# Delta head rewritten: gate rows by a broadcasting transfer, sample products in the chunk loop, projections in forty pieces

## The edit

Beta and the summed gate are packed, turned once, stored to DRAM, and each head reads them back with a transfer that repeats the two rows on 128 partitions (`bb`). The projections of the next head come in 40 pieces of two matmuls (`fill`), at other places. The samples' products with the old states are one series of eight matmuls for new values and outputs together, inside the chunk loop; the new sample states take two matmuls of 512 columns. Key turns move to the last level, history to the head's start, and the norm and gate of the output of head h - 1 to head h (`finish`). Convolutions are cut into halves among the levels. POOL scales the old sample states and spreads the samples' new values; it no longer writes `gb`.

```diff
 # transfers
+            def load_broadcast(h):
+                src = gate_bc[:, h, 0:NTOK].rearrange("(o a) n -> o a n", o=1).to_broadcast([P, 2, NTOK])
+                sp.dma_start(bb, src).then_inc(bb_in, 16)
...
+                if h + 1 < H:
+                    sp.wait_ge(kb_ready, h + 1)
+                    sp.wait_ge(eg_ready, h + 1)
+                    load_broadcast(h + 1)
                 if h + 2 <= H:
                     load_blocks(h + 2, 0, 5)
 # TensorE
-            def part(h, j):
+            def filler(h):
...
+                        for k in range(k0, k0 + 2):
+                            last = mm(banks[2 * (i % 2) + half][:, 0:HALF], wh[blk % RING][:, k, :],
+                                      xT[:, k, half * HALF:(half + 1) * HALF], start=(k == 0), stop=(k == KD - 1))
...
             def delta(h):
-                part(h + 1, 0)
-                part(h + 1, 1)
+                fill = filler(h + 1)
                 if h >= 1:
+                    pe.wait_ge(s_ready, h * (NCH + 1))
                     pe.wait_ge(sn_final, h)
-                    pe.wait_ge(rn_ready, 2 * h)
...
+                fill(1)
+                if h >= 1:
+                    pe.wait_ge(osq_ready, h)
+                sample_sums(0, 3 if h >= 1 else 2)
+                if h >= 1:
+                    output_sums()
+                fill(2)
+                pe.wait_ge(ln_ready, h + 1)
+                pe.wait_ge(v_act_ready, h + 1)
...
+                fill(5)
+                pe.wait_ge(kb_ready, h + 1)
...
-                for c in range(NCH):
-                    mm(b4[:, c * P:(c + 1) * P], gb[:, 0, c], ident[:, :], start=True, stop=True)
-                for c in range(NCH):
-                    mm(b5[:, c * P:(c + 1) * P], gb[:, 1, c], tri[:, :], start=True, stop=True)
-                mm(b6[:, 0:32], gb[0:32, 0, 4], ident[0:32, 0:32], start=True, stop=True)
-                mm(b6[:, 32:64], gb[0:32, 1, 4], tri_s[:, :], start=True, stop=True).then_inc(bc_banked, 1)
...
                 for lv in range(1, LEVELS):
...
                     last.then_inc(y_banked, 1)
+                    fill(1)
                     pe.wait_ge(y_saved, n)
...
+                        last.then_inc(tt_banked, 1)      # U Y now ahead of Y U
...
-                    part(h + 1, 10 + lv)
+                    fill(2 if lv in (3, 4) else 1)
...
+                fill(2)
                 pe.wait_ge(w_ready, h + 1)
                 for c in range(NCH):
...
+                    if c == 0:
+                        for bb_ in range(NB):
+                            last = mm(b6[0:64, P:2 * P], zw_flat[:, 68 * bb_:68 * bb_ + 64], Sb[:, bb_], start=(bb_ == 0), stop=(bb_ == NB - 1))
...
+                    elif c == 1:
...
+                        mm(b6[:, 0:32], o_s[0:32], ident[0:32, 0:32], start=False, stop=True).then_inc(os_banked, 1)
+                        fill(2)
+                    elif c == 2:
+                        pe.wait_ge(vn8_ready, h + 1)
+                        mm(b5[:, :], kdec[0:32, 4], vn8[0:32, 0:4], start=True, stop=True).then_inc(sn_banked, 1)
+                        fill(1)
+                    else:
+                        pe.wait_ge(sn_half, h + 1)
+                        mm(b5[:, :], kdec[0:32, 4], vn8[0:32, 4:8], start=True, stop=True).then_inc(sn_banked, 1)
+                        fill(1)
...
-                for bb in range(NB):
-                    last = mm(b6[:, bb * NT:bb * NT + NT], Sb[:, bb], qgT[:, S0 + bb * NT:S0 + bb * NT + NT],
-                              start=False, stop=(bb == NB - 1))
...
+                fill(8)
```

More of the change, by code:

```diff
@@ L226, in build @@
         eg = b(NTOK)
-        qgT = b(NTOK)
-        dec = b(NTILE, P)
+        qgT = b(NP_TOK)
+        dec = b(NCH, P)
+        dec_s = b(32)
         kbg = b(NTILE, P)
         kdec = b(NTILE, P)
-        kdec8 = b(NB, P)
+        vn8 = b(NB, P)
         vb = b(NTILE, P)
-        LT = b(NTILE, P)
-        AT = b(NTILE, P)
+        LT = b(NCH, P)
+        LT_s = b(32)
+        AT = b(NCH, P)
+        AT_s = b(32)
         MT = b(NCH, P)
-        T = b(NTILE, P)
-        U = b(NTILE, P)
-        Y = b(NTILE, P)
+        T = b(NCH, P)
+        T_s = b(32)
+        U = b(NCH, P)
+        U_s = b(32)
+        Y = b(NCH, P)
+        Y_s = b(32)
         nwT = b(NCH, P)
-        nw8 = b(NB * 36)
         vn = b(NTILE, P)
+        o_s = b(P)
         S = [b(P), b(P)]
@@ L567, in build @@
         conv_done = sem("conv_done")
-        zm_done = sem("zm_done")
+        ey_ready = sem("ey_ready")
+        qk_act_ready = sem("qk_act_ready")
+        v_act_ready = sem("v_act_ready")
+        sq_ready = sem("sq_ready")
+        osq_ready = sem("osq_ready")
+        ss_banked = sem("ss_banked")
+        oss_banked = sem("oss_banked")
+        ln_ready = sem("ln_ready")
+        rn_ready = sem("rn_ready")
+        ro_ready = sem("ro_ready")
+        diff_ready = sem("diff_ready")
+        dec_ready = sem("dec_ready")
+        eg_ready = sem("eg_ready")
+        v_banked = sem("v_banked")
+        vb_ready = sem("vb_ready")
+        kb_ready = sem("kb_ready")
+        q_ready = sem("q_ready")
+        kk_banked = sem("kk_banked")
+        pair_banked = sem("pair_banked")
+        qk_banked = sem("qk_banked")
+        lt_ready = sem("lt_ready")
+        u_ready = sem("u_ready")
+        at_ready = sem("at_ready")
+        qg_ready = sem("qg_ready")
         cg_ready = sem("cg_ready")
@@ L720, in _ @@
             mm, tr = nc.tensor.matmul, nc.tensor.transpose
+            b4, b5, b6, b7 = banks[4], banks[5], banks[6], banks[7]
             pe.wait_ge(ident_in, 16)
-            for t in (0, 1, 2, 3, 4):
+            for t in range(NTILE):
                 _, n = tok(t)
@@ L763, in gate_sums @@
                 gview = tk["gg"]
[L764 to L767, removed]
-            def part(h, j):
[L771 to L783, removed]
+                mm(b4[:, 0:32], tri[:, :], gview[:, 0:4, :], start=True, stop=True)
@@ new lines, in gate_sums, with gate_rows_turned, fill @@
+                mm(b4[:, 32:64], ones[:, :], gview[:, 0:4, :], start=True, stop=True)
+                mm(b4[0:NS_TOK, 64:72], tri_s[:, :], gview[0:NS_TOK, 4, :], start=True, stop=True)
+                mm(b4[0:NS_TOK, 72:80], same_s[:, :], gview[0:NS_TOK, 4, :], start=True, stop=True).then_inc(gcum_banked, 1)
+            def gate_rows_turned():
+                pe.wait_ge(pack_ready, 1)
+                tr(b5[0:80, 0:P], gpack, ident[:, :]).then_inc(rows_banked, 1)
+            def filler(h):
+                done = [0]
+                def fill(m):
+                    for e in range(done[0], done[0] + m):
+                        n, r = divmod(e, 8)
+                        half, k0 = r // 4, r % 4 * 2
+                        i = unit_of(h, n)
+                        blk = 5 * h + n
+                        if r == 0:
+                            pe.wait_ge(wh_in[blk % RING], landed_by(blk))
+                            if i >= 2:
+                                pe.wait_ge(pr_saved, i - 1)
+                        for k in range(k0, k0 + 2):
+                            last = mm(banks[2 * (i % 2) + half][:, 0:HALF], wh[blk % RING][:, k, :],
+                                      xT[:, k, half * HALF:(half + 1) * HALF], start=(k == 0), stop=(k == KD - 1))
+                        if r == 7:
+                            last.then_inc(pr_banked, 1)
+                    done[0] += m
+                return fill
@@ L795, in history, with sample_sums, output_sums @@
                 last.then_inc(pr_banked, 1)
+            def sample_sums(lo, hi):
+                for n in range(lo, hi):
+                    src = rn[:, 2, S0:] if n == 2 else sq[:, n, S0:]
+                    last = mm(b6[:, n * 32:n * 32 + 32], ones[:, :], src, start=True, stop=True)
+                last.then_inc(ss_banked, 1)
+            def output_sums():
+                mm(b7[:, :], ones[:, :], rn[:, 2, 0:S0], start=True, stop=True).then_inc(oss_banked, 1)
             def delta(h):
-                b4, b5, b6, b7 = banks[4], banks[5], banks[6], banks[7]
@@ new lines, in delta @@
+                mm(b5[:, :], ones[:, :], sq[:, 1, 0:S0], start=True, stop=True)
+                history(h + 1)
+                fill(1)
[7 more added lines that the diff above has]
+                pe.wait_ge(v_act_ready, h + 1)
+                for c in range(NCH):
+                    tr(b4[:, c * P:(c + 1) * P], act[:, 2, c * P:(c + 1) * P], ident[:, :])
@@ new lines, in delta @@
+                tr(b6[0:32, 2 * P:3 * P], act[:, 2, S0:], ident[:, :]).then_inc(v_banked, 1)
+                fill(5)
+                pe.wait_ge(kb_ready, h + 1)
+                for c in range(NCH):
+                    cs = slice(c * P, (c + 1) * P)
+                    last = mm(b5[:, cs], act[:, 1, cs], kbT[:, cs], start=True, stop=True)
+                last.then_inc(kk_banked, 1)
+                pe.wait_ge(vb_ready, h + 1)
+                pe.wait_ge(q_ready, h + 1)
```

(145 more changed lines are left out.)

447 lines of the change are left out of this document (229 added, 218 removed).

## What the kernel has to compute

```python
qkv = silu(conv(qkv))                       # kernel width 4, state carried for the samples
q = l2norm(q) * 128 ** -0.5;  k = l2norm(k)
beta = sigmoid(b);  g = -exp(A_log) * softplus(a + dt_bias)
# per token, for each head, as chunks of 128:
#   S = exp(g) * S;  S = S + k (beta * (v - k S));  o = q S
o = o * rsqrt(mean(o * o, -1) + RMS_EPS) * norm_w
o = o * silu(z)
```

## Baseline

| what | value |
|---|---|
| median of 3 runs | 2080.58 us (2072.28 to 2081.58) |
| the profiled execution, its own time | 2084.03 us |
| its span in the profile | 2082.2 us |
| PE busy | 1867.9 us (90%) |
| VectorE (DVE) busy | 798.2 us (38%) |
| ACT busy | 548.1 us (26%) |
| GpSimd (POOL) busy | 335.6 us (16%) |
| PE groups by far the largest in the heads: L780, the projections | 366.7 us, 1440 matmuls |

### Its profile

How to read it: one execution, slowest core, us unless ns; L and a number is a source line. 1 busy time by engine, 2 the same in 40 slices (tenths; PEclk the granted TensorE clock), 3 DMA queues, 4 the chain that set the end, 5 groups by cost and what they waited for, 6 DMA issues and landing times. The chain is left out here.

```text
span 2082.2 us, 27568 instructions
## 1 busy us (share of the span) xinstructions
PE 1867.9 (90%) x10610; PEld 1269.0 (61%) x10610; DVE 798.2 (38%) x1903; ACT 548.1 (26%) x1266; POOL 335.6 (16%) x365
## 2 busy tenths in 40 slices
PE   8998998999899998899988878898998888888988
PEld 6677777777777777678866655457443333343423
DVE  2034544344453431116588834246222222222116
ACT  2223132322313132125566724111111111111100
POOL 0010101011010100103155435000111111111111
PEclk9999999899999999898979999998999999999998
DMA  7141110112102121504310046632999999999946
GB/s 214 44 142 54 32 53 23 52 29 56 54 23 52 31 53 32 173 12 152 106 32 2 11 160 236 224 155 105 370 420 420 417 413 409 398 409 411 402 168 251
DMA packets 160418, 353.95 MB, mean 170 GB/s; under 512 B 36536, under 2 KB 114016, under 8 KB 134368
## 3 DMA queue, kind: packets, MB, share of 16 engines
q1 hardware_dynamic: 139936, 290.63, 37.8%
q0 software_dynamic: 19872, 60.31, 8.2%
q10 hardware_dynamic: 480, 1.25, 0.2%
HBM read 333.09 MB, written 35.27 MB: 177 GB/s over the span
## 5 line engine op out<-in xcount | busy, mean ns | idle before, releaser
L780 PE MATMUL bank<-xT,arena 128*128 128x272 f32 x1440 | 366.7, 406 | 0.6 <-ACT xT L961 0.6
L2587 PE MATMUL bank<-arena,kvt 128*64 128x512 f32 (+1 forms) x816 | 270.2, 639 | 41.7 <-issue 40.8
L780 PEld LDWEIGHTS bank<-xT,arena 128*128 128x128 f32 x1440 | 272.9, 197 | 53.3 <-issue 0.8
L2587 PEld LDWEIGHTS bank<-arena,kvt 128*64 128x64 f32 (+1 forms) x816 | 91.0, 154 | 183.3 <-issue 183.3
L1163 POOL TENSOR_TENSOR arena<-arena 128x512 f32<-128x512 f32 x48 | 52.4, 1092 | 624.3 <-DVE arena L1243 434.9
L2666 PE MATMUL bank<-arena,kvt 128*64 128x512 f32 (+1 forms) x408 | 128.1, 598 | 2.4 <-issue 2.0
L2983 DVE SCALAR_TENSOR_TENSOR kvt<-kvt,arena,bank 128x256 f32<-128x256 f32 x37 | 17.8, 481 | 279.7 <-ACT kvt L2773 279.7
L2587 PE MATMUL bank<-xT,kvt 128*64 128x512 f32 (+1 forms) x208 | 100.8, 641 | 15.0 <-issue 15.0
L2439 POOL DMA_INDIRECT hT<-x_rows,rows_i x37 | 37.6, 1017 | 391.8 <-DVE rows_i L2914 381.7
L2773 ACT ACTIVATE kvt<-bank 128x256 f32<-128x256 f32 x37 | 14.2, 384 | 317.5 <-PE bank L2587 317.5
L1490 PE MATMUL bank<-xT,arena 128*128 128x272 f32 x352 | 82.6, 398 | 7.6 <-PEq L157 7.6
(11 more groups left out here) (513 smaller groups left out, 3219.3 us busy)
## 6 DMA issues: line engine op xcount, KB each, us to landing
arena<-in_w_exp_gate SPq DMA_DIRECT2D x51, 1024.0 KB, 14.1
arena<-in_w_exp_up SPq DMA_DIRECT2D x51, 1024.0 KB, 27.2
arena<-in_w_exp_down SPq DMA_DIRECT2D x51, 1024.0 KB, 27.3
arena<-in_w_in SPq DMA_DIRECT2D x48, 512.0 KB, 4.2
kvt<-in_w_exp_down SPq DMA_DIRECT2D x13, 1024.0 KB
xT<-in_w_exp_gate SPq DMA_DIRECT2D x13, 1024.0 KB
xT<-in_w_exp_up SPq DMA_DIRECT2D x13, 1024.0 KB
arena<-y_rows SPq DMA_DIRECT2D x6, 1536.0 KB, 18.3
```

The lines of the kernel that those rows point to most:

```text
L780: last = mm(banks[2 * (i % 2) + half][:, 0:HALF], wh[blk % RING][:, k, :], xT[:, k, half * HALF:(half + 1) * HALF], start=(k == 0), stop=( ...
L2587: last = mm(banks[2 + 4 * (t % 2)][cols, :], xgT[:, k, cols], ewgu[i % EBUF][:, :, k], start=(k == 0), stop=(k == KD - 1))
```

## Timing with the edit

New time over old: 0.9381, so faster.

The kernel takes 1950.1 us (1948.96 to 1952.82, four runs) where the kernel before took 2081.08 us (the median with a fourth run): 131 us less, a ratio of 0.9381, 95% interval 0.9353 to 0.9409. The profiled execution took 1950.71 us, with a span of 1948.9 us.

The account below looks back on a forecast made before the run. TensorE was taken as the bound of the heads; 7.9 + 1.9 + 2.8 + 2.05 - 0.3 = 14.4 us per head, 115 us in eight heads, gave 1966 us; unsummed stalls less new waits made it 1958 us, between 1930 and 1996.

Parts of the forecast that it names:

- The six waits for the copy of Y: TensorE's wait for the copy of Y in a head's six levels, 4.2 us per head, to be filled with pieces.
- The wait for the normed keys: TensorE's wait for normed keys ahead of the broadcast matmuls, 2.15 us per head, to be filled with pieces.
- The wait ahead of the first chunk: TensorE's idle time before a head's first chunk, 1.0 us per head, to be filled with pieces.
- The dropped work: TensorE work leaving each head: broadcast matmuls 2.8 us, samples' separate output products 2.05 us, less about 0.3 us coming back.
- the 2.8 us for the broadcast products: Broadcast matmuls ahead of the key products leave TensorE, saving 2.8 us per head.
- The products of four columns: The samples' separate output products leave TensorE, saving 2.05 us per head.
- The 0.3 us that the forecast took off: TensorE work that comes back for adding the samples' outputs, about 0.3 us per head.
- The 1.9 us at the head's start: Sixteen projection matmuls there last 5.82 us against 3.91 elsewhere; read as awaiting the output norm, 1.9 us per head gained.
- The clock as a risk: A lower granted clock under a denser TensorE, 0.94 before, would eat only a part of the gain.
- The rival: Weights queue behind the broadcast transfer; TensorE waits some 16 us per head, about 2095 us; chance of any slower result 0.04.
- 7.9 us of idle time: All TensorE idle time in a 92 us head, counted as filled by the pieces, 7.9 us per head.
- stalls not summed: Smaller stalls before sample states and output sums add about 2 us per head; new waits, mainly at head's start, take about 1.

## Review

### Why the prediction was right, and where it was not

**The bound.** The forecast took TensorE as the bound of a head and priced the change by the idle time that it fills and the work that it drops. That held. From one head's sums of squares to the next head's the kernel after takes 74.4 us on average instead of 91.8. Over seven heads that is 121.5 us less, of which 52.1 us are TensorE's idle time (56.6 before, 4.5 after) and 69.4 us its busy time; of the latter at most 32 us come from the half clock, 64.9 us long before and absent after, and the other 37 us from dropped work and from what the waits cost without showing as idle time. The main cause of the 131 us is that TensorE now runs a head through almost without waiting, with less work, at full clock. Three parts of the change were undone, each alone and then together: 41.0 + 37.2 + 13.8 = 92.0 us apart, 93.3 us together, as parts of one busy engine's time add up.

**The waits.** The six waits for the copy of Y were forecast as 4.2 us per head. With the pieces moved back behind the levels the kernel took 1991.1 us instead of 1950.1, so they are worth 41.0 us or 5.1 us per head, the largest part found. The waits that came back are 33.5 us, 4.2 us per head, just as forecast; the other 7.5 us are not idle time in the records. The wait for the normed keys was forecast as 2.15 us per head. With most of the pieces taken from ahead of the key products TensorE waited 2.1 us there in each head, and the kernel took 1971.1 us, 21.0 us or 2.6 us per head more: the wait, less a wait of 0.44 us that went, and a clock that fell in five of eight heads. The wait ahead of the first chunk, forecast as 1.0 us, fell to 0.2 us per head and was not tried apart.

**The dropped work.** Forecast as 2.8 + 2.05 - 0.3 = 4.55 us per head. With products of that size put back as unread work the kernel took 1987.3 us, 37.2 us or 4.65 us per head more. The total is right, its make-up less so: the 2.8 us for the broadcast products were read from records that in part stood at half clock. Put back at full clock, the same number of products is 16.9 us in eight heads, 2.1 us each. The products of four columns are 16.4 us, 2.05 each, as forecast. The other 3.9 us can come from the clock, which fell again in five heads. The 0.3 us that the forecast took off was not tested.

**The 1.9 us at the head's start: the step that failed.** Sixteen projection products lasted 5.82 us at a head's start and 3.91 us elsewhere, and the forecast read this as a hidden wait for the output's norm. It was not a wait. The granted clock was 0.50 through the first 3.9 us of that row, which is worth the 1.9 us, and no wait for the norm stands among TensorE's waits of the kernel before. The true term is larger and lies elsewhere too: 70.8 us of the heads before were at half clock, none after. The heads before grew by 0.42 us for each us at half clock, an estimate of 30 us, where the forecast had 15. The norm itself was small: with it back in its own head the kernel took 1963.9 us, 13.8 us more, of which 11.7 us are TensorE waiting for the squares of the output.

**The clock as a risk.** The forecast said that a denser TensorE might be granted less clock. It went the other way: 0.94 in a head before, 1.00 after. The Trainium skill, page "TensorE: Matmul & The Clock Gate", section "What's actually happening", says that the clock follows how busy TensorE has lately been, so that activity releases it. The traces agree: 0.50 after thin products or idle stretches, 1.00 in dense work.

**A full clock alone did not help.** Two projection pieces moved into the tail of the kernel before kept the clock up there (half clock down from 70.8 to 27.4 us), and it still took 2089.4 us, a ratio of 1.0052 (1.0028 to 1.0077). TensorE then waited 12.7 us longer in eight heads, for the next keys, which end a chain over ScalarE and VectorE, and for copies in the chunks. That took back most of what the clock gave, an estimated 18 us. In the change sixteen small pieces stand between the last chunk and the key products, where the kernel before had the work of eight ahead of its wait for the keys. The change also joins the output's logarithm and exponential to those of the next keys, so that ScalarE loads two function tables per head instead of four; undoing that joining cost 13.8 us. What the number of pieces is worth there was not tried apart.

**The rival.** The slower ending was TensorE waiting for weights behind the broadcast transfer. It did not come: in the heads of the kernel after no wait of TensorE is put down to a transfer. The broadcast was waited for once, by VectorE in the first head, for 6.5 us, while TensorE had work.

**The sum.** The forecast had 7.9 us of idle time, 1.9 us for the supposed stall and 4.55 us of work per head, and about 1 us net for stalls not summed; that gave 1958 us, and 1950.1 was measured. In the trace seven heads gain 17.4 us each and the eighth some 10 us. Of the 17.4 us, 7.4 are idle time and 9.9 busy time; half clock is 3.9 us of the latter by the slope of 0.42, and at most 4.6. So what the sum lacks is above all the clock, of which it had 1.9 us under another name. That the forecast came this near is in part luck: a clock effect was priced as a wait, and the net 1 us was tied to no row. With the three parts undone together some 38 us of the gain remain. In seven heads 12.3 us of that are idle time and up to 18.8 us the clock; how it divides between the samples' products in the chunks and the pieces at the key products was not tried apart.

### What to carry to other kernels

Where one engine has nearly all the work of a stage, cut its independent work into small pieces and set one piece behind every product whose result another engine must fetch; in this kernel that place was worth 41 us of 131. A record that lasts twice as long as its like is to be held against the granted clock of that microsecond before it is called a wait. Filling the engine alone does not help while a chain over the other engines ends the stage: shorten the chain, or give it enough pieces to run behind.

### What the runs showed of the hardware

TensorE's clock fell to half behind some idle stretches of only 1.92 to 2.2 us, though not behind one of 2.51 us in the kernel before, and also with no idle time at all, behind eight products of four columns each that took about 2 us. With one wait of 2.08 to 2.2 us or one such series put into every head of the kernel after, it fell in five of eight heads each time. Six waits of 0.7 us per head, one every 5 to 6 us, did not bring it down: with the levels' pieces moved back it stayed at 1.00 in all heads.

The one wait left on TensorE, 0.44 us per head, ends a run of VectorE instructions of which one is slower than before. In the kernel after, the instruction that makes the first U, VectorE's L1341, took 1.47 us while GpSimd read the same tiles for 1.09 us; the same instruction took 0.74 us in the kernel before, where GpSimd's large product ran beside an instruction that read PSUM. VectorE's timeline of the kernel after, then GpSimd's:

```profile
190.65 1.47 DVE L1341 SCALAR_TENSOR_TENSOR arena<-arena 128x512 f32<-128x512 f32 x1
```

```profile
190.48 1.09 POOL L1249 TENSOR_TENSOR arena<-arena 128x512 f32<-128x512 f32 x1 [28.91 <-DVE arena L1339]
```

The Trainium skill, page "GPSIMD Engine Reference", section "Key points", says that the two engines share an SBUF interface and contend when VectorE reads two SBUF operands. This trace agrees, with 1.47 against 0.74 us. No run here changed the order of these two instructions alone, so that the 0.44 us come from this overlap is likely but not shown.
